# A decoder trunk whose first normalization is applied after its matmuls, with a four-piece store at the end

**Profile.** The page is one execution under the profiler, slowest core; times in us unless marked ns, Lnnn a source line. Parts: engine busy times, 40 slices in busy tenths (PEclk is TensorE's granted clock), DMA queues, the critical chain, the costliest instruction groups (busy, mean ns, idle before and its releaser), DMA issues.

```text
span 559.4 us, 6840 instructions
## 1 busy us (share of the span) xinstructions
PE 534.9 (96%) x2743; PEld 455.8 (81%) x2743; DVE 421.2 (75%) x452; ACT 348.6 (62%) x369; POOL 32.9 (6%) x66
## 2 busy tenths in 40 slices
PE   2999999999999999999999999999999999999992
PEld 1999898888888888877888888888888888888881
DVE  3884577856555656588898879889788988898865
ACT  5643745854543444385677776777677776777743
POOL 5432000000000000021000000000000000000003
PEclk9999999999999999999999999999999999999996
DMA  8976654453445555483999987999879999799201
GB/s 295 378 261 216 194 193 151 154 162 137 151 150 171 205 174 203 152 337 146 337 343 381 365 308 295 380 365 377 315 300 361 376 377 324 288 358 383 86 1 78
DMA packets 34836, 143.04 MB, mean 256 GB/s; under 512 B 2840, under 2 KB 4944, under 8 KB 22384
## 3 DMA queue, kind: packets, MB, share of 16 engines
q1 hardware_dynamic: 33840, 141.30, 70.4%
q0 software_dynamic: 672, 1.24, 0.7%
q10 hardware_dynamic: 288, 0.00, 0.0%
HBM read 141.49 MB, written 1.05 MB: 255 GB/s over the span
## 4 chain that ended last, share of the span: by engine, by line
PE 93%; DVE 2%; DMA 1%; ACT 1%; POOL 1%; issue 0%; SPq 0%; POOLq 0%; DVEq 0%
PE ps L1219 83%; PE ps L1496 2%; DMA raw<-in_w_in 1%; PE ps L1554 1%; PE ps L1544 1%; PE ps L1279 1%; PE ps L1301 1%; PE ps L1390 1%; POOL x2g L543 1%; PE ps L1331 1%; ACT w_hi L558 1%; PE ps L1291 0%; DVE w_lo L799 0%; PE ps L1324 0%; PE ps L1453 0%
## 5 line engine op out<-in xcount | busy, mean ns | idle before, releaser
L799 DVE TENSOR_TENSOR w_lo<-raw,w_hi 128x2048 fp32r<-128x2048 f32 (+2 forms) x99 | 221.8, 2243 | 71.8 <-ACT w_hi L558 69.8
L558 ACT ACTIVATE w_hi<-raw 128x2048 fp32r<-128x2048 f32 (+2 forms) x99 | 185.4, 1877 | 88.3 <-PE ps L1219 87.3
L1219 PE MATMUL ps<-w_hi,xg_hi 128*128 128x512 f32 x192 | 77.1, 402 | 1.0 <-DVE xg_lo L1060 1.0
L1219 PE MATMUL ps<-w_hi,xg_lo 128*128 128x512 f32 x192 | 75.2, 392 | 0.0
L1219 PE MATMUL ps<-w_lo,xg_hi 128*128 128x512 f32 x192 | 74.9, 390 | 0.0
L1219 PE MATMUL ps<-w_hi,hT_hi 128*128 128x512 f32 (+2 forms) x192 | 73.9, 385 | 0.7 <-DVE hT_lo L840 0.7
L1219 PE MATMUL ps<-w_hi,hT_lo 128*128 128x512 f32 (+2 forms) x192 | 72.6, 378 | 0.0
L1219 PE MATMUL ps<-w_lo,hT_hi 128*128 128x512 f32 (+2 forms) x192 | 72.4, 377 | 0.0
L1219 PEld LDWEIGHTS ps<-w_hi,xg_hi 128*128 128x128 f32 x192 | 36.3, 189 | 8.1 <-issue 1.2
L1219 PEld LDWEIGHTS ps<-w_hi,xg_lo 128*128 128x128 f32 x192 | 36.1, 188 | 7.8
L1219 PEld LDWEIGHTS ps<-w_hi,hT_hi 128*128 128x128 f32 x192 | 36.1, 188 | 7.0 <-DVE hT_lo L840 0.9
(11 more groups left out here) (269 smaller groups left out, 910.6 us busy)
## 6 DMA issues: line engine op xcount, KB each, us to landing
raw<-in_w_gate_up SPq DMA_DIRECT2D x52, 1024.0 KB, 4.9
raw<-in_w_in SPq DMA_DIRECT2D x22, 1024.0 KB, 5.3
raw<-in_w_down SPq DMA_DIRECT2D x20, 1024.0 KB, 5.4
raw_more<-in_w_gate_up SPq DMA_DIRECT2D x12, 1024.0 KB, 4.8
raw_more<-in_w_down SPq DMA_DIRECT2D x12, 1024.0 KB, 5.4
raw<-in_w_o SPq DMA_DIRECT2D x4, 1024.0 KB, 5.0
raw<-in_w_c_out SPq DMA_DIRECT2D x2, 1024.0 KB, 4.8
raw<-in_w_b_out SPq DMA_DIRECT2D x2, 1024.0 KB, 4.8
```

The lines of the kernel that those rows point to most:

```text
L558: act.activation(dst, src, ACT.Copy).then_inc(hi_ready, 1)
L799: dve.tensor_tensor(dst, src, hi, ALU.subtract).then_inc(lo_ready, 1)
L1219: ins = pe.matmul(dst, a, b, start=first and i == 0, stop=last and i == 2, skip_group_check=True)
```

**Starting point.**

| | before |
|---|---|
| time of the profiled execution | 561.16 us |
| its span | 559.4 us |
| mean granted TensorE clock | 0.992 of full |
| TensorE busy | 534.9 us, 96% |
| VectorE busy | 421.2 us, 75% |
| ScalarE busy | 348.6 us, 62% |
| GpSimd busy | 32.9 us, 6% |
| share of TensorE in the chain that ended last | 93% |
| longest wait of TensorE: the first transpose, for the scaled x (L825) | 11.1 us, once |
| all other waits of TensorE for another engine | 2.2 us |
| last matmul of L1219 ends | 546.0 us |
| final scaling on ScalarE (L783) | starts at 554.40 us, 1.15 us |

**Task.**

```python
def rmsnorm(x, g):
    y = x * rsqrt(mean(x * x, axis=-1) + EPS)
    return y * g

def reference(x, ...):
    h = rmsnorm(x, norm_mix)
    c_q, c_kv, k_r, sg_u, sg_v, cb, cc, ch, ga, gb, gc = split_cols(h @ w_in, IN_SIZES)
    y_a = mla_branch(c_q, c_kv, k_r, ...) @ w_a_out      # rmsnorm of c_q and c_kv, up-projections, rotary, causal attention
    y_b = spatial_gating_branch(sg_u, sg_v, ...) @ w_b_out   # gelu(u) * mix(rmsnorm(gelu(v)))
    y_c = short_conv_branch(cb, cc, ch, conv_w) @ w_c_out    # cb * causal 3-tap convolution of cc * ch
    merged = sigmoid(ga) * y_a + sigmoid(gb) * y_b + sigmoid(gc) * y_c
    x = x + merged @ w_o
    x = x + hier_moe(rmsnorm(x, norm_ffn), ...)   # 4 groups of 8 experts, top 1 group, top 2 experts
    return rmsnorm(x, final_norm)
```

**Modification.** At the start, x is no longer scaled before it is transposed. Each tile is transposed as it lands, ScalarE makes the hi part straight from PSUM with the gain as its scale (four pieces of 128x128), and VectorE the lo part (four pieces). The first weight half is loaded and split in two parts of two blocks each, and the order of the first four halves becomes q 0, kv 0, q 1, kv 1. The sums of squares and the root are worked out behind that, and the root is put in later: at the q and kv scalings (with the mean squares corrected by the root squared), at the key's rotary part, as the scale of the activations of the gating branch and of the three gates, and in the convolution branch through a row of roots that two added matmuls transpose (one product with the squared row for cc times ch, one with the row itself for cb). GpSimd makes the first root after its small loads.

At the end, the last scatter runs hi for both tiles and then lo, and signals each of its four pieces; the final gain of tile 1 moves from GpSimd into VectorE's last scaling, tile 0 is scaled by ScalarE, both in two pieces, and the result is stored in four transfers. ScalarE and VectorE read the control word (whether a group is overfull) before the last group instead of after it.

```diff
-H_CQ, H_CKV, H_CB, H_CC, H_QUP, H_KVUP, H_CH, H_SGV, H_SGU = 0, 2, 4, 6, 8, 10, 11, 13, 15
+H_CQ, H_CKV, H_CB, H_CC, H_QUP, H_KVUP, H_CH, H_SGV, H_SGU = 0, 1, 4, 6, 8, 10, 11, 13, 15
+H_CQ_SUMMED = H_CQ + 3
...
+                halves[h0 + (2 * j if h0 < H_CB else j)] = (win_d[:, 4 * j:4 * j + 4, c0:c0 + n], 4, n)
...
                 sp.dma_start(xs[:, t, :], x_d[:, t, :]).then_inc(x_in[t], 16)
-            for n in range(N_MIX):
+                sp.dma_start(half_view(raw, RAW, 0)[:, 2 * t:2 * t + 2, :], halves[0][0][:, 2 * t:2 * t + 2, :])\
+                    .then_inc(raw_landed[0] if t else first_blocks_in, 16)
+            for n in range(1, N_MIX):
...
+            for c in range(2):
+                v = slice(BANK * c, BANK * c + BANK)
+                for t in (0, 1):
+                    sp.wait_ge(y1_ready if t else y0_ready, c + 1)
+                    sp.dma_start(out_d[:, t, v], xs[:, t, v]).then_inc(stored, 16)
+            sp.wait_ge(stored, 32 * T)
...
-            pool.wait_ge(final_gain_in, 16)
-            for c in range(2):
-                v = slice(BANK * c, BANK * c + BANK)
-                pool.wait_ge(x2_ready, T * c + 2)
-                last = pool.tensor_tensor(x2g[:, 1, v], x2[:, 1, v], g_row[:, v], ALU.mult)
-            last.then_inc(x2g_ready, 1)
...
+            act.dma_start(g_mix[:], norm_mix[0].rearrange("(p k) -> p k", k=KD)).then_inc(mix_gain_in, 16)
+
+            def turned_x_hi(b):
+                t, k0 = b % T, 4 * (b // T)
+                act.wait_ge(h_turned, b + 1)
+                for k in range(4):
+                    act.activation(hT_hi[:, k0 + k, P * t:P * t + P], ps[:, 4 + b, P * k:P * k + P], ACT.Copy,
+                                   scale=g_mix[:, k0 + k:k0 + k + 1]).then_inc(hThi_ready, 1)
+
+            def first_split_hi(j):
+                act.wait_ge(raw_landed[0] if j else first_blocks_in, 16)
+                act.activation(split_half(0)[0][:, 2 * j:2 * j + 2, :], raw_half(0)[:, 2 * j:2 * j + 2, :], ACT.Copy)\
+                    .then_inc(hi_ready if j else first_blocks_hi, 1)
+
+            act.wait_ge(mix_gain_in, 16)
+            turned_x_hi(0)
+            first_split_hi(0)
+            turned_x_hi(1)
+            first_split_hi(1)
+            split_hi(1)
+            turned_x_hi(2)
+            turned_x_hi(3)
...
-                act.wait_ge(x_in[t], 16)
-                squares(0, t, xs[:, t, :], h_f[:, 4 * t:4 * t + 4, :].rearrange("p a b -> p (a b)"))
-            split_hi(0)
-            act.wait_ge(r0_ready, 1)
-            act.activation(xn[:, 1, :], xs[:, 1, :], ACT.Copy, scale=stat[:, 0, 2, 1:2]).then_inc(xn1_ready, 1)
-            split_hi(1)
-            for b in range(2 * T):
-                t, k = b % T, 4 * (b // T)
-                v = slice(P * t, P * t + P)
-                act.wait_ge(hf_ready, b + 1)
-                act.activation(hT_hi[:, k:k + 4, v], h_f[:, k:k + 4, v], ACT.Copy).then_inc(hThi_ready, 1)
...
+                if n == 0:
+                    for t in range(T):
+                        act.wait_ge(x_in[t], 16)
+                        squares(0, t, xs[:, t, :], xn[:, t, :])
...
-            for g in range(NG):
-                group(g, g < NG - 1)
+            for g in range(NG - 1):
+                group(g, True)
             act.wait_ge(ctl_ready, 1)
             over = act.value_load(ctl[0:1, 0:1], min_val=0, max_val=1)
+            group(NG - 1, False)
...
-            act.wait_ge(x2g_ready, 1)
-            act.activation(xs[:, 1, :], x2g[:, 1, :], ACT.Copy, scale=stat[:, 5, 2, 1:2]).then_inc(y1_ready, 1)
+            for c in range(2):
+                v = slice(BANK * c, BANK * c + BANK)
+                act.activation(xs[:, 0, v], x2g[:, 0, v], ACT.Copy, scale=stat[:, 5, 2, 0:1]).then_inc(y0_ready, 1)
...
+                if norm in (1, 2):
+                    then(dve.tensor_tensor(stat[:, norm, 0, :], stat[:, norm, 0, :], root_square[:], ALU.mult))
...
-            mean_square(0, D)
-            r = refine(0, r0_ready)
-            dve.tensor_scalar(xn[:, 0, :], xs[:, 0, :], r[:, 0:1], None, ALU.mult).then_inc(xn0_ready, 1)
...
+            def turned_x_lo(b):
+                t, k0 = b % T, 4 * (b // T)
+                dve.wait_ge(hThi_ready, 4 * b + 4)
+                for k in range(4):
+                    v = slice(P * t, P * t + P)
+                    ins = dve.scalar_tensor_tensor(hT_lo[:, k0 + k, v], ps[:, 4 + b, P * k:P * k + P],
+                                                   g_mix[:, k0 + k:k0 + k + 1], hT_hi[:, k0 + k, v],
+                                                   ALU.mult, ALU.subtract)
+                ins.then_inc(hTlo_ready, 1)
+
+            def first_split_lo(j):
+                dve.wait_ge(hi_ready if j else first_blocks_hi, 1)
+                v = slice(2 * j, 2 * j + 2)
+                (hi, dst), src = split_half(0), raw_half(0)
+                dve.tensor_tensor(dst[:, v, :], src[:, v, :], hi[:, v, :], ALU.subtract)\
+                   .then_inc(lo_ready if j else first_blocks_lo, 1)
+
             dve.wait_ge(mix_gain_in, 16)
-            for k in (0, 4):
-                for t in range(T):
-                    b = T * (k // 4) + t
-                    dve.wait_ge(h_turned, b + 1)
-                    dve.tensor_tensor(h_f[:, k:k + 4, P * t:P * t + P],
-                                      ps[:, 4 + b, :].rearrange("p (a b) -> p a b", b=P),
-                                      g_mix[:, k:k + 4].unsqueeze(2).to_broadcast([P, 4, P]), ALU.mult)\
-                       .then_inc(hf_ready, 1)
-                for t in range(T):
-                    b = T * (k // 4) + t
-                    v = slice(P * t, P * t + P)
-                    dve.wait_ge(hThi_ready, b + 1)
-                    dve.tensor_tensor(hT_lo[:, k:k + 4, v], h_f[:, k:k + 4, v], hT_hi[:, k:k + 4, v], ALU.subtract)\
-                       .then_inc(hTlo_ready, 1)
+            turned_x_lo(0)
+            first_split_lo(0)
+            turned_x_lo(1)
+            first_split_lo(1)
             split_lo(1)
-
+            turned_x_lo(2)
+            turned_x_lo(3)
+            split_lo(2)
...
+                    then(dve.tensor_copy(root_row, ps[:, 4, P:P + SEQ].unsqueeze(1)))
+                    dve.tensor_tensor(mean_row, root_row, root_row, ALU.mult)
...
-                split_lo(n + AHEAD)
-                if n == H_CKV:
+                if n:
+                    split_lo(n + AHEAD)
+                if n == 1:
+                    mean_square(0, D)
+                    r0 = refine(0, r0_ready)
+                    dve.tensor_scalar(half_root[:], r0, 0.5, None, ALU.mult).then_inc(half_root_ready, 1)
+                    for t in range(T):
+                        ins = dve.tensor_copy(tile_rows[:, t, :], r0[:, t:t + 1].to_broadcast([P, P]))
+                    ins.then_inc(rows_ready, 1)
+                    then(dve.tensor_tensor(root_square[:], r0, r0, ALU.mult))
...
+                    then(dve.tensor_tensor(z, z, mean_row.to_broadcast([P, 4, SEQ]), ALU.mult))
...
+                    then(dve.tensor_tensor(bT_f[:], bT_f[:], root_row.to_broadcast([P, 4, SEQ]), ALU.mult))
...
-                dve.wait_ge(output_done, c + 1)
                 for t in range(T):
+                    dve.wait_ge(output_done, T * c + t + 1)
                     dve.tensor_tensor(x2[:, t, v], xs[:, t, v], ps[:, 4 + 2 * t + c, :], ALU.add).then_inc(x2_ready, 1)
             dve.wait_ge(x2_ready, 2 * T)
-            then(dve.tensor_tensor(x2g[:, 0, :], x2[:, 0, :], g_row[:], ALU.mult))
+            dve.wait_ge(final_gain_in, 16)
+            dve.tensor_tensor(x2g[:, 0, :], x2[:, 0, :], g_row[:], ALU.mult).then_inc(x2g_ready, 1)
             dve.wait_ge(ssq_ready, T * 6 + 2 * T)
             then(dve.tensor_tensor(stat[:, 5, 0, :], ssq_half[:, 0, :], ssq_half[:, 1, :], ALU.add))
             mean_square(5, D)
+            dve.wait_ge(x2g_ready, 1)
             r = refine(5, r5_ready)
-            dve.tensor_scalar(xs[:, 0, :], x2g[:, 0, :], r[:, 0:1], None, ALU.mult).then_inc(y0_ready, 1)
+            for c in range(2):
+                v = slice(BANK * c, BANK * c + BANK)
+                dve.scalar_tensor_tensor(xs[:, 1, v], x2[:, 1, v], r[:, 1:2], g_row[:, v], ALU.mult, ALU.mult)                   .then_inc(y1_ready, 1)
...
+            def turn_x(b):
+                t, k0 = b % T, 4 * (b // T)
+                pe.wait_ge(x_in[t], 16)
+                for k in range(4):
+                    ins = pe.transpose(ps[:, 4 + b, P * k:P * k + P], xs[:, t, k0 + k:D:KD], ident[:])
+                ins.then_inc(h_turned, 1)
+
+            def first_half(j, t):
+                pe.wait_ge(lo_ready if j else first_blocks_lo, 1)
+                pe.wait_ge(hTlo_ready, t + 1)
+                (hi, lo), v = split_half(0), slice(P * t, P * t + P)
+                for k in range(2 * j, 2 * j + 2):
+                    ins = three(ps[:, t, 0:QR], hT_hi[:, k, v], hT_lo[:, k, v], hi[:, k, :], lo[:, k, :], k == 0, False)
```

(144 more changed lines are left out.)

3 lines of the change are left out of this document (removed).

**Estimate beforehand.** TensorE was taken to bound the kernel: 560.8 - 2.0 (head) + 0.4 (row matmuls) - 1.3 (tail) + 0.2 (small stalls) = 558.1, lowered to 557.9 us because VectorE's count is cautious. Range: 555.6 to 559.8, 8 chances in 10.

**Effect.** The kernel now needs 1.5% more time.

| | before | after |
|---|---|---|
| median time, 4 runs each | 561.43 us (560.39 to 562.42) | 570.12 us (567.73 to 571.16) |
| span of the profiled execution | 559.4 us | 567.8 us |
| mean granted TensorE clock | 0.992 | 0.992 |
| TensorE busy | 534.9 us | 546.6 us |

The ratio is 1.0151, with a 95% interval of 1.0129 to 1.0173. The kernel became 8.7 us slower, where 3 us faster was forecast.

The account below looks back on a forecast made before the run.

Parts of the forecast that it names:

- The strongest case named for a slower kernel: Head and convolution: VectorE's added work delays weight splits and stalls TensorE, a 3 us loss, about 562.8 us; slower: 0.03.
- The head: Start of kernel: first product six microseconds earlier, mostly lost to VectorE's and ScalarE's splits; net gain 2.0 us.
- The first product was to start near 9.7 us: Head: from 5.3 us, about 1.0 for transposes, 1.1 hi part, 1.1 lo part, about 1.0 weight blocks' lo part.
- The convolution half was to be ready at 28.3 us: End of head: first convolution half's lo part ready near 28.3 us; matmuls before it would have allowed 26.5.
- Counted was 0.4: Convolution branch: the two added row matmuls cost about 0.4 us.
- The convolution stage: VectorE gets two more 128x1024 products, 1.3 us each; most of it fits in slack.
- The tail: End of kernel: without GpSimd's gain and 0.51 us before the first sum, root about 1.4 us earlier; 1.3 counted.

**Why the prediction was wrong.**

The prediction was 557.9 us (555.6 to 559.8), faster; the change measured 570.12 us, slower by 8.7.

**The main cause.** The two new tiles for roots (two words per partition, 32 bytes each as allocated) pushed every tile behind them 64 bytes on, while the split weights ahead of them stayed. In 512-column products the distance between the streamed weights and the loaded activations was no longer a multiple of 512 bytes, and such products went from 227.3 to 233.3 ns, start to start, through the whole kernel. The kernel before with nothing but that shift took 570.29 us against 560.60; the kernel after with the shift taken back took 560.53.

**The step that failed.** The forecast said "TensorE bounds the kernel" and then counted only where TensorE starts earlier and where the tail gets shorter. It took the products' own pace as given. In a kernel that is 96% products, that was the term with the most weight, and it was left out of the sum. The groups of the trace count 1,530 products of 512 columns with `w_hi` or `w_lo`. By the timelines, neighbours among them start 230.3 ns apart on average before and 235.9 ns after (1,465 pairs in each): 5.6 ns times 1,530 is 8.6 us. The shift alone cost 8.2 us between the two profiled executions and 9.7 us between the medians. The strongest case named for a slower kernel, VectorE's added work, was not it: beyond the head TensorE has no new wait. The hint was in the diff: tiles added ahead of a pad called `to_a_kilobyte`, whose length did not change.

**The Trainium skill on this.** Its page "SBUF — State Buffer", section "Who interferes with whom", gives TensorE two read ports, one for the streamed operand and one for weight loads, independent of each other, and says that TensorE never waits on anyone. By that, moving tiles would change nothing, and the time would have been that of the kernel at its old addresses, 560.5 us. The measurement decides: with one operand moved by 64 bytes the same instructions took 1.8% longer.

**The head: -2.0 was forecast, and it became longer.** Up to the product behind the small transposes it took 44.79 us, 0.6 us more than before (44.17; with its tiles 512 bytes lower, the kernel before took 43.54). That TensorE would start earlier and then be held by VectorE's splits held; three delays were missing from the sum, and only the last of them was tested by itself. Rows of the kernel after, ahead of the first convolution half:

```profile
6.33 1.28 ACT L574 ACT_TABLE_LOAD   x1 [6.33 <-PE ps L1394]
...
10.93 0.69 PE L1273 MATMUL ps<-w_hi,hT_hi 128*128 128x384 f32 x1 [2.45 <-DVE w_lo L866]
...
17.14 0.45 ACTq L591 DMA_DIRECT2D pos_i<-in_positions  x1
...
22.36 0.17 DVE L880 CAST pos_f<-pos_i 128x2 f32<-128x2 int32 x1 [1.29 <-DMA pos_i<-in_positions]
```

The first product was to start near 9.7 us (the terms given for it add up to 9.5) and started at 10.93. ScalarE's table load of 1.28 us now falls behind the wait for x (at 6.33 us), where before it ran ahead of it:

```profile
1.72 1.28 ACT L561 ACT_TABLE_LOAD   x1 [1.72 <-PEq L1625]
```

The forecast left that out. Then TensorE ran slowly, as rows of its timeline in the same kernel show:

```profile
15.14 0.52 PE L1273 MATMUL ps<-w_lo,hT_hi 128*128 128x384 f32 x1
15.46 0.52 PE L1273 MATMUL ps<-w_hi,hT_lo 128*128 128x384 f32 x1
...
16.91 0.34 PE L1273 MATMUL ps<-w_hi,hT_lo 128*128 128x384 f32 x1
17.09 0.34 PE L1273 MATMUL ps<-w_hi,hT_hi 128*128 128x384 f32 x1
```

Before, 16 transposes had run from 11.12 us on, and the first products were fast at once; now eight transposes with idle time between them precede. That this order alone decides it is not shown: with the old start, and only the expert stage's tiles moved, the first 11 products behind 16 transposes (from 10.32 us, with 0.19 us of idle time between) were slow too. The twelve cost TensorE about 12 x 0.147 = 1.8 us. The Trainium skill, "TensorE: Matmul & The Clock Gate", section "What's actually happening", has TensorE at 1.2 GHz when idle and 2.4 GHz when busy; the 0.32 us agree with that.

Last, VectorE stood idle 1.29 us for the positions, at 22.36 us. ScalarE issued them only at 16.77 and 17.14 us, behind its turned blocks, and they took five microseconds to land. The forecast named angles as work, not the moved load. The convolution half was to be ready at 28.3 us and started at 30.82:

```profile
30.82 0.38 PE L1273 MATMUL ps<-hT_hi,w_hi 128*128 128x256 f32 x1 [0.89 <-DVE w_lo L826]
```

With the positions loaded first (and the tiles at their old addresses) it started at 28.77 us, near the forecast, and the time fell to 559.22 us, where the old addresses alone gave 560.53. The slow first products did not set the start of this half in the kernel after: TensorE's work ahead of it was done near 29.9 us, and it waited 0.89 us for VectorE's split. What remains of the head's gain is then spent a second time behind that half: from the first small transpose to the next convolution product TensorE took 2.8 us instead of 1.9, for 0.64 us of new row products and for VectorE's copy and square of the row of roots (0.44 and 0.42 us), which it must wait out. Counted was 0.4. That the queue of small loads on GpSimd, now earlier, also moved the landing of x and of the weights was not tested.

**The convolution stage: right.** Two more products on VectorE of 1.2 us each fit in slack; at the old addresses the stretch to the expert stage is 212.27 us, before it was 212.26.

**The tail: -1.3 was forecast, -1.6 measured.** Timeline of the tail after:

```profile
557.26 2.47 DVE L1253 TENSOR_TENSOR x<-xs,ps 128x512 f32<-128x512 f32 x4
...
560.91 0.15 DVE L1258 TENSOR_TENSOR stat<-ssq_half 128x2 f32<-128x2 f32 x1
...
561.35 0.72 POOL L507 TENSOR_TENSOR stat<-stat,neg_half 128x2 f32<-128x2 f32 x1 [301.83 <-DVE stat L838]
...
562.75 1.33 ACT L810 ACTIVATE xs<-x2g,stat 128x512 f32<-128x512 f32 x2 [2.22 <-DVE stat L848]
562.75 1.42 DVE L1264 SCALAR_TENSOR_TENSOR xs<-x,stat,g_row 128x512 f32<-128x512 f32 x2
563.50 1.83 SPq L469 DMA_DIRECT2D out<-xs  x4
```

From the last `y_hi` to the end it is 11.78 us, against 13.39. GpSimd's product with the final gain, which had taken 3.48 us and ended last, is gone, and the first sum follows the last `y_lo` without the 0.51 us of before. One part was larger than seen: the small sum of the squares took 1.10 us beside GpSimd's product before and takes 0.15 us now. Both in the trace before; the second row gives the shortest, median and longest of GpSimd's two pieces in ns, and where they began:

```profile
551.68 1.10 DVE L1207 TENSOR_TENSOR stat<-ssq_half 128x2 f32<-128x2 f32 x1
...
L543 POOL TENSOR_TENSOR x2g<-x,g_row x2: 1278/1761/2244, 549.3 to 550.5; 128x512 f32<-128x512 f32 x2
```

The Trainium skill, "SBUF — State Buffer", section "Who interferes with whom", says that a VectorE instruction with two SBUF inputs contends with a GpSimd one that reads SBUF. The trace before agrees from both sides: the small sum, begun at 551.68 us, ended when GpSimd's second piece did, at 552.76; and that piece, begun just behind VectorE's two-input product of 1.29 us (128x1024), took 2.24 us where GpSimd's first had taken 1.28. In the profiled execution of the kernel at its old addresses the tail took 13.1 us, with the four stores issued over 2.77 us instead of 1.83; why was not looked into, and with the positions early it was 11.8 again.

**What to carry to other kernels.**

A change that adds a tile moves every tile behind it. In a kernel bound by matmuls, compare the addresses of streamed and loaded operands before and after, and hold their distance; a pad that rounds to a boundary has to shrink with each tile put ahead of it. When a trace shows the same instructions each 1 to 3% longer at an unchanged granted clock, look at placement before anything in the schedule, and test it with two small unused tiles in the old kernel. And when a start is rearranged, list every load and table load that moves with it: one small load, issued some 15 us later, took back 1.3 us of a gain that had been counted on arithmetic alone.

**What the runs showed of the hardware.**

- The distance between the two operands of an fp32r product sets its pace. At 0 modulo 512 bytes, 512 streamed columns took 227.3 ns; at 64 modulo 512, 233.3 ns (2.6% more). Only 0 and 64 modulo 512 were tried; others, and the reason, stay open.
- The faster pace is one that TensorE settles into. Behind a break (transposes or other small products) the second to fourth product of 512 columns start about 232 ns apart in the kernel before as in the kernel after. From the fourteenth on it is 226.7 ns before, 233.4 ns after (mean of 885 intervals each): with the shift the pace stays where it began.
- It does not go the same way for all forms. Products that stream 256 columns of the activations with the weights as loaded operand start 120.0 ns apart at the old addresses and 117.8 ns apart in the kernel before with its tiles 64 bytes on: faster by 2%. In the kernel after, the first 96 are at 113.5 ns and the other 192 at 117.7; what made the first 96 faster still is open.
- Products of 384 streamed columns started 173 ns apart at either placement (22 intervals from 15.81 to 19.62 us before, 22 from 22.01 to 25.82 us after).
- TensorE's first 12 products of 384 columns ran at half pace in the records' granted clock of 1.00, so a pace has to be read from starts, not from that column alone. The kernel before has this too in some executions: with only the expert stage's tiles moved, 11 such products started 0.32 us apart.
